# One adding transfer for both halves of a weight chunk in two convolution layers

### What is the reference?

```python
def conformer_conv_mixer(h, w_in, conv_w, conv_b, ln_g, ln_b, w_out):
    proj = h @ w_in
    val, glu_gate, z = jnp.split(proj, 3, axis=-1)
    u = val * jax.nn.sigmoid(glu_gate)
    u = causal_depthwise_conv(u, conv_w) + conv_b      # 31 taps
    u = jax.nn.silu(layer_norm(u, ln_g, ln_b))
    return (u * jax.nn.silu(z)) @ w_out
...
for i in range(4):                                     # mixers A, B, C, A
    if i % 3 == 0:
        x = x + conformer_conv_mixer(rms_norm(x, a_norm[j]), a_w_in[j], ...)
...
```

### What was edited?

Within chunks 1 to 23 of each layer A both halves are summed now, the second z halves too, and one DMA on GpSimd adds the whole 128x2048 chunk once ScalarE has written both halves of WL. Both halves' readers wait for that one transfer. GpSimd issues it in slot s for chunk s + 1 behind the first three additions of the slot (z chunks: in every other slot, behind two). ScalarE's order stands in an unchanged function; it negates the second z halves as well, because `summed` holds for them.

```diff
--- before.py
+++ after.py
@@ -320,10 +320,16 @@
 
         def summed(i, n):
 
-            return i == 0 and n == 1 or any(f < i < f + KE + (KE // 2 if n == 0 else 0) or i == f + KE + KE // 2 + 1 for f in FIRST_A)
+            return i == 0 and n == 1 or joint(i) or any(i == f + KE + KE // 2 + 1 for f in FIRST_A)
+
+        def joint(i):
+
+            return any(f < i < f + KE + KE // 2 for f in FIRST_A)
 
         def wait_low(eng, i, n):
-            if summed(i, n):
+            if joint(i):
+                eng.wait_ge(w_sum[i % 2][1], i)
+            elif summed(i, n):
                 eng.wait_ge(w_sum[i % 2][n], i)
             else:
                 eng.wait_ge(w_lo, i, n)
@@ -371,7 +377,12 @@
                         act.act(halves(WL, i)[n], r, ACT.Copy, scale=-1.0).then_inc(w_hi, i, n, "low")
 
         def split_lo(pool, i, which=(0, 1)):
-            if i < len(specs):
+            if i < len(specs) and joint(i):
+                if 1 in which:
+                    for n in range(2):
+                        pool.wait_ge(w_hi, i, n, "low")
+                    pool.dma_add(WL[:, (i % 2) * 2048:(i % 2 + 1) * 2048], raw_slot(i)).then_inc(w_sum[i % 2][1], i, by=16)
+            elif i < len(specs):
                 for n, (r, h, l) in enumerate(zip(halves(WR, i), halves(WH, i), halves(WL, i))):
                     if n not in which:
                         continue
@@ -1329,19 +1340,18 @@
                 pads()
             for slot in range(2 * KE + 1):
                 n = PLAN[slot]["add"]
+                m = (slot - KE) // 2
                 if slot < KE:
-                    split_lo(pool, c0 + slot + 1, (0, 1) if slot == 0 else (1,))
+                    conv_gpsimd(pool, j, n[:3])
+                    split_lo(pool, c0 + slot + 1)
                     if j == 0 and slot == 0:
                         pads()
-                    conv_gpsimd(pool, j, n[:len(n) // 2])
-                    split_lo(pool, c0 + slot + 2, (0,))
-                    conv_gpsimd(pool, j, n[len(n) // 2:])
+                    conv_gpsimd(pool, j, n[3:])
+                elif slot < 2 * KE - Z_LATE and slot % 2 == 0 and m + 1 < KE // 2:
+                    conv_gpsimd(pool, j, n[:2])
+                    split_lo(pool, c0 + KE + m + 1)
+                    conv_gpsimd(pool, j, n[2:])
                 else:
-                    m = (slot - KE) // 2
-                    if slot < 2 * KE - Z_LATE and slot % 2 == 0:
-                        split_lo(pool, c0 + KE + m + 1, (1,))
-                    elif slot < 2 * KE - Z_LATE and m + 2 < KE // 2:
-                        split_lo(pool, c0 + KE + m + 2, (0,))
                     conv_gpsimd(pool, j, n)
             split_lo(pool, c0 + KE + KE // 2)
             for i in range(0, KE, 2):
```

### What does the profiler show before the change?

How to read it: one execution, slowest core, us unless ns; L and a number is a source line. 1 busy time by engine, 2 the same in 40 slices (tenths; PEclk the granted TensorE clock), 3 DMA queues, 4 the chain that set the end, 5 groups by cost and what they waited for, 6 DMA issues and landing times.

```text
span 2594.2 us, 31715 instructions
## 1 busy us (share of the span) xinstructions
PE 2549.5 (98%) x12043; PEld 2053.2 (79%) x12043; DVE 1509.1 (58%) x2434; ACT 1231.4 (47%) x1944; POOL 1514.1 (58%) x935
## 2 busy tenths in 40 slices
PE   8999999999999999999999999999999999999998
PEld 6777787878777787888888877878876778788887
DVE  6999764165585714444450899976498743532202
ACT  5887644254564633222232688754335553422322
POOL 2999765444444366444455499966535547644653
PEclk9999999999999999999999999999999999999999
DMA  8776434434334123333333677543422242233221
GB/s 196 177 177 144 121 96 93 98 81 76 77 75 74 57 98 86 96 96 97 97 98 98 155 169 179 132 114 109 114 94 85 67 139 97 85 98 98 98 98 65
DMA packets 296439, 279.12 MB, mean 108 GB/s; under 512 B 17813, under 2 KB 258671, under 8 KB 296288
## 3 DMA queue, kind: packets, MB, share of 16 engines
q1 hardware_dynamic: 281472, 223.94, 31.0%
q0 software_dynamic: 14816, 53.16, 10.0%
HBM read 228.75 MB, written 5.84 MB: 90 GB/s over the span
## 4 chain that ended last, share of the span: by engine, by line
PE 82%; DVE 11%; ACT 3%; issue 2%; DMA 1%; POOL 1%; SPq 0%; DVEq 0%; POOLq 0%; ACTq 0%
PE ps L64 80%; DVE AR L81 4%; DVE AR L73 2%; DVE ps L81 2%; PE ps L67 2%; DVE HL L81 1%; ACT L70 1%; ACT AR L70 1%; ACT HT L70 1%; DMA WR<-in_a_w_in 1%; DVE X L73 1%; POOL AR L73 0%; ACT HH L70 0%; DVE ST L97 0%; SPq L118 0%
## 5 line engine op out<-in xcount | busy, mean ns | idle before, releaser
L73 POOL TENSOR_TENSOR WL<-WR,WH 128x1024 fp32r<-128x1024 f32 x324 | 818.7, 2547 | 763.1 <-ACT WH L70 763.1
L64 PE MATMUL ps<-HH,WH 128*128 128x512 f32 x3080 | 1224.9, 398 | 4.2 <-ACT HH L70 1.2
L64 PE MATMUL ps<-HL,WH 128*128 128x512 f32 x3080 | 1193.1, 390 | 1.3 <-DVE HL L81 1.3
L64 PE MATMUL ps<-HH,WL 128*128 128x512 f32 x3080 | 1094.4, 390 | 2.4 <-DMA WL<-WR 2.3
L64 PEld LDWEIGHTS ps<-HH,WH 128*128 128x128 f32 x3080 | 578.7, 188 | 146.8 <-issue 16.2
L64 PEld LDWEIGHTS ps<-HL,WH 128*128 128x128 f32 x3080 | 579.2, 188 | 126.6 <-issue 7.9
L64 PEld LDWEIGHTS ps<-HH,WL 128*128 128x128 f32 x3080 | 578.0, 188 | 124.4 <-DMA WL<-WR 2.8
L70 ACT ACTIVATE WH<-WR 128x1024 fp32r<-128x1024 f32 (+1 forms) x405 | 409.2, 1047 | 486.3 <-PE ps L64 443.0
L81 DVE SCALAR_TENSOR_TENSOR ps<-AR,CW,ps 128x512 f32<-128x512 f32 x654 | 454.5, 751 | 18.4 <-ACT ps L70 11.4
L73 POOL TENSOR_TENSOR AR<-AR 128x512 f32<-128x512 f32 x200 | 306.2, 1831 | 17.3 <-ACT AR L70 10.1
L70 ACT ACTIVATE AR<-ps 128x512 f32<-128x512 f32 (+3 forms) x265 | 132.0, 522 | 272.1 <-PE ps L64 175.9
(11 more groups left out here) (184 smaller groups left out, 2178.4 us busy)
## 6 DMA issues: line engine op xcount, KB each, us to landing
WR<-in_a_w_in SPq DMA_DIRECT2D x96, 512.0 KB, 5.2
WL<-WR POOLq DMA_DIRECT2D x81, 512.0 KB, 5.7
WR<-in_c_w_in SPq DMA_DIRECT2D x64, 512.0 KB, 5.3
WR<-in_a_w_out SPq DMA_DIRECT2D x16, 1024.0 KB, 4.9
WR<-in_b_w_in SPq DMA_DIRECT2D x16, 1024.0 KB, 8.6
WR<-in_b_w_in SPq DMA_DIRECT2D x32, 512.0 KB, 11.4
WR<-in_w_mlp_in SPq DMA_DIRECT2D x16, 1024.0 KB, 5.4
WR<-in_w_mlp_out SPq DMA_DIRECT2D x16, 1024.0 KB, 5.0
```

What stands on the lines that cost most here:

```text
L64: return Op(None if self.e is None else self.e.matmul(o, l, r, start=first, stop=last, skip_group_check=True))
L73: return Op(None if self.e is None else self.e.tensor_tensor(o, a, b, op))
```

### How fast was the old version?

| | |
|---|---|
| median time (3 runs) | 2596.78 us (2595.8 to 2599.55) |
| the profiled execution, its own time | 2595.92 us |
| its span | 2594.2 us |
| PE, DVE, ACT, POOL busy | 98%, 58%, 47%, 58% |
| granted TensorE clock, mean | 0.997 |
| GpSimd subtractions to WL, 128x1024 | 324, 2547 ns each |
| adding transfers WL<-WR | 81, 512 KB each, 5.7 us to landing at the median |

### Did it help?

The edit cost 1.9% of the run time.

The changed kernel takes 2648.38 us (median of 4 runs, 2645.2 to 2648.59), the kernel before 2596.95 us on the same chip: a ratio of 1.0193, 95% interval [1.0181, 1.0206], or 51.4 us more. The profiled execution has a span of 2646.7 us. Nearly all of it arises in the two layers A, of which the second begins at about 1,440 us in both traces. The four aggregations of layer norm statistics that close the convolution of a layer (VectorE, line 100) are a good milestone; here are their first and last start, before and then after.

The account below looks back on a forecast made before the run. The prediction took TensorE to bound the gate and value slots, so that only the landing of low weights could move the end. It summed 2596.8 + 7 (late landing) + 5 (raw slot) to 2609 us, range 2594 to 2645.

Parts of the forecast that it names:

- TensorE bounds the slots, so relief of GpSimd wins nothing: Gate and value slots of both convolution layers: TensorE sets the time from 104.50 us on, so unloading GpSimd wins nothing.
- The joint sum lands too late for TensorE: Chunk 9: joint transfer issued near 129.9 us, its sum landing near 138, six us after TensorE wants it.
- The loss comes mostly once per layer, 3 to 4 us, because TensorE, pushed back, then stays back: 7 us for both layers: Convolution layers: GpSimd some 3 us earlier leaves 3 to 4 us of late landing, mostly once per layer; about 7 for both.
- The raw slot is freed later: 5 us allowed, 2 to 3 us in some twenty slots if it binds: Both layers: load of the chunk two further on starts about 6 us later, after the sum lands; 5 us more allowed.
- The length of the transfer: Landing of the joint transfer at chunk 9: 5.7 us for a half, 2.6 more for another 0.5 MB at 205 GB/s.
- the terms of 7 and 5 us: Both layers: about 7 us for low weights landing late, plus 5 us allowed for later raw slot loads.

### Why was the prediction wrong?

The main cause, outright: the joint transfer was queued on GpSimd behind additions that wait for ScalarE's products, and ScalarE makes those behind its own waits for TensorE and for weight loads. The low weights that TensorE wants next thus hang on what TensorE has just done. With the transfer moved ahead of the additions, and nothing else changed, the kernel took 2615.6 us instead of 2648.4, so 32.8 of 51.4 us come from the place in the queue. The other 18.3 us stay with the transfer first in its slot, and they come from the coupling of the halves: the gate half's transfer goes out only when the value half is copied as well. Two kernels with a transfer for each half, which differ only in whether the gate half's goes out half a slot earlier on its own copies or at the start of the slot after both, took 2597.9 and 2614.7 us, 16.8 apart. By place, in the first layer: 11.2 us until chunk 8, 4.5 from there to the z chunks, 8.0 in the z chunks; the second layer adds 27.8.

Point by point, against the forecast of 2609 us (2594 to 2645):

- **TensorE bounds the slots, so relief of GpSimd wins nothing.** Right in what it says of GpSimd. It was read from 104.50 us on; ahead of that, from 60 to 104 us, the chain of the kernel before was VectorE's, and there the forecast did not look. GpSimd became 63 us less busy, and with the second z halves summed by transfers of their own but nothing joined the time stayed at 2597.9 us.
- **The joint sum lands too late for TensorE.** Right in kind: waits for adding transfers went from 2.3 us to 34.5. But not where the forecast put it, six us late at chunk 9. There the transfer was issued at 133.86 and landed in 8.2 us, and TensorE, by then 11.2 us late from the slots before, read it at 143.23 without a wait. The landing was taken as 5.7 us and 2.6 for the second 0.5 MB; 7.0 us was measured at the median, and 8.2 for the seven transfers issued between 100 and 200 us. The second term was well sized (the shortest landings are 4.4 us for a half and 6.9 for the joint transfer), the first was a median that already held some delay. The Trainium skill, "DMA: Bandwidth & Descriptors", section "Anatomy of one DMA — SWDGE (gpsimd) path", gives a fit of about 2 us plus bytes over 436 GB/s, by which another 0.5 MB would be 1.2 us, an estimate from the page's figures. The traces agree in the step of the medians (7.0 less 5.7 is 1.3), not in that of the shortest landings, 2.5 us; what these leave for a transfer without bytes, about 1.9 us by estimate, is near the page's 2.
- **The loss comes mostly once per layer, 3 to 4 us, because TensorE, pushed back, then stays back: 7 us for both layers.** This is the step that failed. Between chunks 5 and 8 it held: TensorE did not wait for a sum and gained back 1.9 us. But it was pushed back more, and again. In the first slots, where the forecast had no term, it was 13.1 us late by chunk 5 of the first layer, and still 11.7 with the transfer first in its slot, so there the place in the queue is not what costs. And staying back heals only where the transfer's issue does not depend on TensorE. In the z chunks it does: the transfer stands behind two additions, their products behind the SiLU of the z half that TensorE has just finished. One round takes 12.98 us where two z halves took 11.9, and a delay of TensorE delays the transfer by as much; 8.0 us in the first layer and 9.1 in the second. With the z chunks put back the kernel took 2625.7 us (22.7 less), and with only the z chunks joined 2619.0 (21.7 more than before). The forecast had GpSimd spared a subtraction in each z chunk, and no cost there at all.
- **The raw slot is freed later: 5 us allowed, 2 to 3 us in some twenty slots if it binds.** Right in kind. Between 122 and 176 us the chain runs through transfer, load, copies, products and additions in rounds of 26.9 and 26.3 us for two chunks, against 24.0 before, and TensorE loses 2.8 us from chunk 8 to chunk 12. So it costs about 1.4 us in two slots there, and not 2 to 3 in each. With only chunks 1 to 15 joined the kernel stood 28.4 us above the one before, for both layers; that is what the terms of 7 and 5 us should have covered. Most of it is the early part and not this loop. The end of the range, 2645, fell short by 3 us; that it came so near is luck, since it was made of another sum.
- **The length of the transfer.** The forecast used it as a cost of each landing. It mattered only with the transfer late in its slot. Cut into two at the same late place the transfers gave back 19.7 us; cut into two at the start of the slot they gave back 1 us (2614.7 against 2615.6), which is within the noise. The Trainium skill, in the section "Bandwidth" of the page "DMA: Bandwidth & Descriptors", has the rule to batch DMAs to 1 MiB or more for at least 75% of peak. By the queue's rows this case gained little: 53.16 MB took 10.0% of the span before, 61.54 MB 10.9% after, by estimate 205 and 213 GB/s. What the joining costs here is waiting, which no rate shows.
- **Not in the forecast: the clock.** Behind some of TensorE's stalls the granted clock falls to its lower level of 1.2 GHz: the stretch of 90 to 100 us has a mean of 0.66 behind a stall of 3.04 us, and 24 matmuls where the same stretch had 34. In both layers this takes at most about 15 of the 51 us, an estimate from the mean clocks of all stretches of 10 us. It stands in the experiments too (at most 7 of the 18 us with the transfer first in its slot). The kernel before shows no such stretch in its layers A. That the stalls bring it about is a reading: no run took it away by itself.

What stays open is how the last 18.3 us divide between the gate half's own wait for the value half's copies and the raw slot that is freed a little later by it. For chunk 5 of the first layer the trace with the transfer first in its slot shows both: ScalarE begins to copy the gate half 4.7 us later than before, and the transfer is issued 8.1 us after that instead of 2.3. That it is not the length of the transfer is shown. No run separates the two, and none was made for the early slots alone.

### What carries over to other kernels?

When two transfers are merged, the first reader gets the later of their times, so follow back each thing that stands ahead of the merged one in its issuer's order until it ends at a load or at the reader itself. If it ends at the reader, there is a loop, the excess of its round time over the reader's own pace is paid again and again, and no shift of the reader heals it. Put the issue ahead of work that waits: here that alone gave back 32.8 of 51.4 us. And price such a change in every stage: the forecast took its price at chunk 9, where TensorE then did not wait, and the loss arose in the slots before it and in the z slots.

### What did the runs show of the hardware?

- An adding transfer between two buffers in SBUF landed in 5.7 us for 0.5 MB and in 7.0 us for 1 MB (medians). The shortest landings were 4.4 and 6.9 us, so that another 0.5 MB costs 2.5 us where nothing disturbs it, by estimate about 210 GB/s.
- A short stall of TensorE can cost about twice its length: 3.04 us of waiting at 91.86 us were followed by the lower clock, and the next 32 matmuls of the chain took 10.33 us, where 32 took 7.55 us with the transfer first in its slot (stall of 0.89 us, clock at 1.00). A stall of 2.33 us at 93.11 us in the kernel before was followed by no drop (1.00 from 90 to 100 us), and one of 1.94 us at 182.61 was followed by one (0.83), so the length of the stall alone does not tell.
